# Last expert unit folded back by matmul, x kept in SBUF, units ending S, P, head norm split, routing trimmed

### Which function is being tuned?

```python
for l in range(DEPTH):                                   # DEPTH = 2
    h = rmsnorm(xp, norm1_g[l])
    q, k, v, u = project(h, w_in[l], q_norm_g[l], k_norm_g[l], pos_p)
    att = diff_finish(prompt_attention(q, k, v, lam), subln_g[l], lam_init)   # diff_finish: rmsnorm of each head
    cnv = conv_branch(u_ext, conv_w[l], conv_b[l], conv_ln_g[l], conv_ln_b[l])
    xp = xp + jnp.concatenate([att, cnv], axis=-1) @ w_out[l]
    xp = xp + hier_moe(rmsnorm(xp, norm2_g[l]), w_router_group[l], w_router_expert[l],
                       w_gate[l], w_up[l], w_down[l])
    ...                                                  # the same for xs, with paged caches

def hier_moe(h, w_rg, w_re, w_gate, w_up, w_down):
    ...                                                  # best group, then the best two of its four experts
    hg = jnp.einsum('nd,edf->nef', x, w_gate)
    hu = jnp.einsum('nd,edf->nef', x, w_up)
    act = jax.nn.silu(hg) * hu * gates[..., None].astype(x.dtype)
    y = jnp.einsum('nef,efd->nd', act, w_down)
```

### What was edited?

The units end with S and P in place of P and S. The last unit's rows are no longer added in HBM: TensorE turns that unit's one-hot token lists, multiplies them with the unit's rows, and VectorE adds the product to x, which GpSimd has loaded back from `x_rows` into SBUF. The next layer's norm reads x there and writes its normed copy elsewhere, ScalarE sums all squares, and outputs are stored from SBUF. The order of work in the last two units, the slots of the last unit's weights and the refills for the next layer change with it. The norm of a block's heads is cut in three parts spread over three items of the attention loop. In the routing the prefix counts take 3 matmuls for 6, the softmax exponentials are asked for once, and the split of the shares moves behind `order_ok`.

```diff
-KINDS = "SSPABABABPS"
+KINDS = "SSPABABABSP"
...
-        s = last_use.index(min(last_use))
+        s = min((s for s in range(SLOTS_MOE) if s != X_SLOT or last_unit_of(q) < LAST), key=lambda s: last_use[s])
...
# SyncE
-                sp.wait_ge(layer_go, l + 1)
-                for t in range(SAMPLE):
-                    sp.dma_start(x[:, t, :], from_prompt[t * P:(t + 1) * P, :]).then_inc(x_in[t], 16)
...
+                    for t in range(TILES):
+                        sp.wait_ge(x_in[t], l * 16 + 16)
+                        sp.dma_start(x_rows[t * P:t * P + rows_of[t], :], x[0:rows_of[t], t, :]).then_inc(x_out, 16)
...
-                    for s in sorted((3, 4, 5), key=lambda s: LAST_USE[s]):
+                    soon = [s for s in (4, 5, 3) if LAST_USE[s] < max(LAST_USE)]
+                    for s in soon:
                         layer_weights(s, l + 1)
...
-            sp.dma_start(o["y_prompt"].rearrange("b s d -> (b s) d"), x_rows[0:SEQ, :]).then_inc(final_out, 16)
+            for t in range(SAMPLE):
+                sp.wait_ge(x_in[t], DEPTH * 16 + 16)
+                sp.dma_start(y_prompt[t * P:(t + 1) * P, :], x[:, t, :]).then_inc(final_out, 16)
...
# TensorE: prefix counts
-                pe.matmul(bank[7][:, 0:width + EXPERTS], cs("before"), chosen, start=True, stop=True)
-                for later in range(1, TILES + 1):
-                    mm = pe.matmul(bank[7][:, later * EXPERTS:width + EXPERTS], ones, ...)
+                pe.matmul(bank[7][:, 0:width + EXPERTS], ones, by_four, start=True, stop=True)
+                pe.matmul(bank[7][:, width:width + EXPERTS], ones, chosen[:, 0:EXPERTS], start=False, ...)
+                pe.matmul(bank[7][:, 0:width], cs("before"), chosen, start=False, ...).then_inc(cum_ps, 1)
...
# TensorE: units
-                    if u == UNITS - 2:
-                        down(u, range(FC - 1))
-                        turn_hidden(u + 1)
-                        down(u, range(FC - 1, FC))
...
+                gate_or_up(LAST, 0, range(KC // 2))
+                turn_hidden(LAST - 1)
+                gate_or_up(LAST, 0, range(KC // 2, KC))
+                down(LAST - 1)
+                gate_or_up(LAST, 1)
+                hot_turned()
+                turn_hidden(LAST)
+                down(LAST)
...
+                for t in range(TILES):
+                    if t >= 2:
+                        pe.wait_ge(x_in[t - 2], l * 16 + 32)
+                    for j in range(2):
+                        mm = pe.matmul(bank[2 * ((t + 1) % 2) + j][0:rows_of[t], :],
+                                       hot_t[:, (t + 1) % TILES, 0:rows_of[t]], ye[:, LAST % 2, j * F:(j + 1) * F],
+                                       start=True, stop=True)
+                    mm.then_inc(fin_ps, 1)
...
# GpSimd
-                for e in range(UNITS):
+                for e in range(LAST):
...
-                pool.sem_inc(layer_go, 1)
+                pool.wait_ge(slot_used[X_SLOT], l * loads_of(X_SLOT) + loads_of(X_SLOT))
+                for t in range(TILES):
+                    pool.dma_start(x[0:rows_of[t], t, :], x_rows[t * P:t * P + rows_of[t], :]).then_inc(x_base, 16)
...
# VectorE
+                v.wait_ge(x_base, l * 16 * TILES + 16 * TILES)
+                for t in range(TILES):
+                    n = rows_of[t]
+                    v.wait_ge(fin_ps, l * TILES + t + 1)
+                    for j in range(2):
+                        xs = x[0:n, t, j * F:(j + 1) * F]
+                        last = tt(xs, xs, bank[2 * ((t + 1) % 2) + j][0:n, :], ALU.add)
+                    last.then_inc(x_in[t], 16)
...
-                    if n % 4 == 0 and n >= 4:
-                        finish_rows(n // 4 - 1)
+                    if n >= HEADS and n % HEADS == 0:
+                        scale_rows(n // HEADS - 1)
+                    if n >= HEADS and n % HEADS == 1:
+                        roots_of_rows()
+                    if n >= HEADS and n % HEADS == 2:
+                        finish_rows()
...
+                tt(by_two[:, 2 * EXPERTS:], chosen_after[:, EXPERTS:], chosen_after[:, 0:blocks], ALU.add)
+                tt(by_four, by_two[:, 2 * EXPERTS:], by_two[:, 0:blocks], ALU.add)
                 v.drain().then_inc(m_ok, 1)
...
                 v.tensor_copy(order_i[0:1, :], ranks[0:1, 3, :]).then_inc(order_ok, 1)
+                shares_of_tokens()
```

More of the change, by code:

```diff
@@ L95 @@
 SEGMENTS, RANK_AT = segments()
-ADDS = sum(len(parts) for parts in SEGMENTS)
+ADDS = sum(len(parts) for parts in SEGMENTS[:-1])
+LAST = UNITS - 1
+X_SLOT = SLOTS + 1
 def places_of(u):
@@ L131, in slot_plan @@
     for u in range(UNITS):
-        steps += [(u + 1, 0), (u + 1, 1)] * (u + 1 < UNITS) + [(u, 2)]
+        if u == LAST - 1:
+            steps += [(LAST, 0), (u, 2), (LAST, 1)]
+        else:
+            steps += [(u + 1, 0), (u + 1, 1)] * (u + 1 < UNITS) + [(u, 2)]
     last_use = [-1] * SLOTS_MOE
@@ L312, in hybrid_step @@
         xe_t = probs_flat.rearrange("p (s c n) -> p s c n", s=2, n=P)
+        hot_t = xe_t[:, 1 - LAST % 2, 3:8, :]
+        xn_t = w_last[:, :].rearrange("p (t n) -> p t n", t=SAMPLE)
+        xn_s = u_t[0:DEC, 2:4, BUF:]
         v_flat = v_rows[:, :, :].rearrange("p t n -> p (t n)")
@@ L393, in hybrid_step @@
         x_again = sem("x_again")
+        x_out = sem("x_out")
+        x_base = sem("x_base")
+        hot_ps = sem("hot_ps")
+        hot_t_ok = sem("hot_t_ok")
+        fin_ps = sem("fin_ps")
         page_in = [sem(f"page_in{s}") for s in range(8)]
@@ L679, in _ @@
                     load_heads(sp, l + 1)
-                    layer_weights(0, l + 1)
+                    for s in (3, 4, 5, 0):
+                        if s not in soon:
+                            layer_weights(s, l + 1)
                 sp.wait_ge(spill_ok, l + 1)
@@ L695, in _ @@
                         sp.sem_inc(tick, 1)
-            sp.wait_ge(layer_go, DEPTH + 1)
-            sp.dma_start(o["y_prompt"].rearrange("b s d -> (b s) d"), x_rows[0:SEQ, :]).then_inc(final_out, 16)
-            sp.dma_start(o["y_sample"].rearrange("b s d -> (b s) d"), x_rows[SEQ:TOK, :]).then_inc(final_out, 16)
-            sp.wait_ge(final_out, 32)
+            y_prompt = o["y_prompt"].rearrange("b s d -> (b s) d")
+            for t in range(SAMPLE):
+                sp.wait_ge(x_in[t], DEPTH * 16 + 16)
+                sp.sem_inc(tick, 1)
+                sp.dma_start(y_prompt[t * P:(t + 1) * P, :], x[:, t, :]).then_inc(final_out, 16)
+            sp.wait_ge(x_in[SAMPLE], DEPTH * 16 + 16)
+            sp.sem_inc(tick, 1)
+            sp.dma_start(o["y_sample"].rearrange("b s d -> (b s) d"), x[0:DEC, SAMPLE, :]).then_inc(final_out, 16)
+            sp.wait_ge(final_out, 16 * TILES)
             sp.wait_ge(u_out, DEPTH * 48)
@@ L950, in _ @@
                         values(n - 1)
-                    if n % 4 == 2 and n > 4:
-                        turn_o(n // 4 - 1)
+                    if n % HEADS == 3 and n > HEADS:
+                        turn_o(n // HEADS - 1)
                     if n == 5:
@@ L979, in sampled_norms @@
                     pe.wait_ge(dec_q, l + 1)
-                    pe.matmul(bank[5][:, 0:32], ones, o_dec[:, 1, :], start=True, stop=True).then_inc(dec_r, 1)
+                    pe.matmul(bank[5][:, 0:32], ones, o_dec[:, 1, :], start=True, stop=True).then_inc(dec_t, 1)
                 def project(t, ks):
@@ L1042, in _ @@
                 width = TILES * EXPERTS
-                pe.matmul(bank[7][:, 0:width + EXPERTS], cs("before"), chosen, start=True, stop=True)
-                for later in range(1, TILES + 1):
[L1045 to L1048, removed]
+                pe.matmul(bank[7][:, 0:width + EXPERTS], ones, by_four, start=True, stop=True)
+                pe.matmul(bank[7][:, width:width + EXPERTS], ones, chosen[:, 0:EXPERTS], start=False, stop=True,
+                          skip_group_check=True)
+                pe.matmul(bank[7][:, 0:width], cs("before"), chosen, start=False, stop=True,
+                          skip_group_check=True).then_inc(cum_ps, 1)
                 def early_list(u):
@@ L1053, in early_list @@
                     for t in range(TILES):
-                        mm = pe.matmul(bank[1][:, u * PAY:(u + 1) * PAY], hot[:, u % 2, t, :], pay[:, t, :],
+                        mm = pe.matmul(bank[1][:, u * PAY:u * PAY + 3], hot[:, u % 2, t, :], pay[:, t, 0:3],
                                        start=(t == 0), stop=(t == TILES - 1))
@@ L1139, in _, with hot_turned @@
                     unit_list(u)
[L1140 to L1147, removed]
-                    if u == UNITS - 2:
-                        down(u, range(FC - 1))
-                        turn_hidden(u + 1)
-                        down(u, range(FC - 1, FC))
-                    else:
-                        down(u)
+                def hot_turned():
+                    for t in range(TILES):
+                        dst = bank[5][:, t * P:(t + 1) * P] if t < SAMPLE else bank[4][:, 0:P]
```

(109 more changed lines are left out.)

139 lines of the change are left out of this document (62 added, 77 removed).

### What did one profiled run look like?

One profiled execution on the slowest core, in us unless ns is written; L12 is line 12 of the kernel. 1 busy time (PEld: TensorE's weight loads), 2 busy tenths in 40 slices (PEclk: granted clock), 3 DMA queues, 4 the chain that ended last, 5 costly groups with the idle time before them and its releaser, 6 DMA issues.

```text
span 1393.2 us, 17881 instructions
## 1 busy us (share of the span) xinstructions
PE 1190.3 (85%) x5908; PEld 537.4 (39%) x5908; DVE 559.3 (40%) x1152; ACT 260.4 (19%) x1094; POOL 205.8 (15%) x161
## 2 busy tenths in 40 slices
PE   4989996999678999889378999878996789998893
PEld 3444444445333333223143444454453333332231
DVE  4569966642462101100047699656324621010000
ACT  2003564221100000000010236433201000000000
POOL 0004751000010021110100056500000100211201
PEclk9989997799879999999769999867997799998997
DMA  9601552484277999997680035504842779999963
GB/s 300 246 1 60 151 163 68 122 302 196 108 295 279 401 389 396 393 393 270 217 266 0 1 98 161 174 8 140 310 170 108 302 260 398 386 396 395 391 232 82
DMA packets 104507, 314.54 MB, mean 226 GB/s; under 512 B 12489, under 2 KB 13059, under 8 KB 104349
## 3 DMA queue, kind: packets, MB, share of 16 engines
q1 hardware_dynamic: 90880, 281.10, 54.1%
q0 software_dynamic: 8032, 17.59, 5.1%
q10 hardware_dynamic: 5500, 14.67, 2.8%
HBM read 294.84 MB, written 33.87 MB: 236 GB/s over the span
## 4 chain that ended last, share of the span: by engine, by line
PE 59%; DVE 17%; DMA 14%; issue 3%; DVEq 3%; SPq 1%; ACT 0%; POOLq 0%; POOL 0%; ACTq 0%
PE pair L1092 11%; DMA ring<-in_w_gate 10%; PE pair L999 9%; PE bank L1092 8%; PE pair L1119 7%; PE pair L791 5%; PE pair L750 5%; DVE bank L1669 4%; PE bank L710 4%; DVE conv L1655 3%; DMA x_rows<-qk_t,rows_g 2%; PE bank L791 2%; PE pair L864 2%; DVE u_t L1554 2%; PE pair L867 1%
## 5 line engine op out<-in xcount | busy, mean ns | idle before, releaser
L1092 PE MATMUL bank<-ring,probs 128*32 128x512 f32 (+2 forms) x736 | 152.9, 642 | 26.0 <-DMA ring<-in_w_gate 26.0
L1092 PE MATMUL pair<-ring,probs 128*32 128x512 f32 (+2 forms) x832 | 163.7, 609 | 6.0 <-DMA ring<-in_w_gate 4.1
L1119 PE MATMUL pair<-ring,v_rows 128*32 128x512 f32 (+2 forms) x704 | 141.9, 594 | 1.9 <-DVE qk_t L2101 1.9
L1554 DVE TENSOR_TENSOR probs<-bank,vec_g 128x512 f32<-128x512 f32 x44 | 28.3, 686 | 285.7 <-PE bank L710 285.7
L791 PE MATMUL pair<-ring,feat 128*128 128x512 f32 (+1 forms) x320 | 137.2, 609 | 1.6 <-ACT v_rows L1265 1.6
L750 PE MATMUL pair<-feat,ring 128*128 128x512 f32 x256 | 119.9, 632 | 9.1 <-DVE u_t L1554 8.1
L1513 POOL DMA_INDIRECT x_rows<-qk_t,rows_g x38 | 57.6, 1517 | 455.3 <-DVE qk_t L2101 309.5
L1669 DVE SCALAR_TENSOR_TENSOR bank<-u_t,conv_w,bank 128x512 f32<-128x512 f32 x142 | 107.2, 755 | 11.4 <-issue 0.9
L1502 POOL DMA_INDIRECT qk_t<-xn_rows,rows_g x22 | 23.9, 1086 | 411.3 <-DVE rows_g L2005 349.7
L1092 PEld LDWEIGHTS bank<-ring,probs 128*32 128x32 f32 (+2 forms) x736 | 45.4, 129 | 99.9 <-issue 73.2
L1092 PEld LDWEIGHTS pair<-ring,probs 128*32 128x32 f32 (+2 forms) x832 | 51.9, 126 | 81.2 <-issue 76.8
(11 more groups left out here) (285 smaller groups left out, 1644.9 us busy)
## 6 DMA issues: line engine op xcount, KB each, us to landing
ring<-in_w_gate SPq DMA_DIRECT2D x26, 2048.0 KB, 20.1
ring<-in_w_down SPq DMA_DIRECT2D x24, 2048.0 KB, 21.9
ring<-in_w_up SPq DMA_DIRECT2D x22, 2048.0 KB, 18.7
ring<-in_w_in SPq DMA_DIRECT2D x10, 2048.0 KB, 14.1
x<-in_cache_k SPq DMA_DIRECT2D x64, 256.0 KB, 3.3
x<-in_cache_v SPq DMA_DIRECT2D x64, 256.0 KB, 2.8
w_last<-in_w_gate SPq DMA_DIRECT2D x4, 2048.0 KB, 9.6
x<-in_w_up SPq DMA_DIRECT2D x4, 2048.0 KB, 19.5
```

Of the source, the lines that this page charges most:

```text
L1092: mm = pe.matmul(bank[2 + 2 * b + j][rows, :], xe_t[:, b, k, rows], slots[s][:, k * F:(k + 1) * F], start=(k == 0), stop=(k == KC - 1))
L1119: mm = pe.matmul(bank[j][rows, :], hid_t[:, b, k, rows], slots[s][:, k * D + j * F:k * D + (j + 1) * F], start=(k == 0), stop=(k == FC - 1))
L1554: return v.tensor_tensor(out, in0, in1, op)
```

### What were the times without the change?

| | us |
|---|---|
| median of 3 runs (1391.1 to 1395.38) | 1394.11 |
| the profiled execution's own time | 1395.06 |
| its span in the profile | 1393.2 |
| TensorE matmul busy (85% of the span) | 1190.3 |
| VectorE busy (40%) | 559.3 |
| ScalarE busy (19%) | 260.4 |
| GpSimd busy (15%) | 205.8 |

### Did it help?

Run time went down by 4.0%.

The kernel after takes 1336.78 us (median of 4 runs, 1335.4 to 1339.63) beside 1393.62 us for the kernel before (4 runs): a ratio of 0.9596, 95% interval 0.9573 to 0.9619, so 57 us less. The profiled execution after has a span of 1334.0 us.

A forecast was written before the change was run, and what follows sets the result against it. Expert weights bound it up to about 617 us, then TensorE to the last down, then DMA latency. Savings of 16 + 7 + 8 + 2 = 33 us gave 1361 us, range 1345 to 1379.

The forecast's parts named there:

- the head norm I count as nothing: Norm of the attention heads: its change was given no gain in the sum of 33 us.
- 13 to 16 us more: Between layers: time the norm takes once x stands, as from reload to matmul in the kernel before.
- The reload: Layer's end: unit 9's single add and the reload of x were to run under the last unit's up and down.
- some 12 us after the last down: Layer's end: x complete after ten matmuls of 8.9 us with VectorE's adds behind them.
- The term for the gap between the layers: Last down of layer 0 to the next layer's matmuls: 26 us instead of 42, 16 us saved.
- The tail: End of layer 1: stores from SBUF end 14 to 15 us behind the last down instead of 21.7, 7 us saved.
- The end of the units: Last expert units, S ahead of P: the wait for a second gate moves back; 4 us each layer, 8 together.
- The routing: Routing: counts fall from 2.01 us to about half, shares delay the first lists; 1 us each layer, 2 in the sum.

### Why was the prediction wrong?

The direction was right and the size was not: 33 us were forecast and 57 measured (1393.62 to 1336.78 us), because the sum counted only the end of the expert stage and the routing. Of the 59.2 us between the two profiled spans the terms of that sum gave 21.5, the attention stages 27.5, layer 0's start 4.3 and the projections 5.8. Why the projections are shorter is not shown.

**The main cause was counted as nothing.** The prediction said "the head norm I count as nothing". This was its failed step. The norm over each block of attention heads is work of VectorE. Cutting it in three parts, with TensorE's transposing of the finished heads moved one item of the attention loop later, took 22 us by itself, within 6.4, on the kernel before, and putting it back into one piece in the kernel after cost 17 us, within 6 (25.1 us between the profiled spans). The attention stages went from 91.9 and 94.9 us to 79.8 and 82.0 us with this part alone, and the whole change brought them to 79.4 and 79.9. VectorE does as much work as ever there; what counts is that a norm of 5.9 us stood in one piece ahead of the softmax weights of the next item, for which TensorE waited 5.72 us. The prediction gave no reason for counting it as nothing; VectorE is busy only 40% of the span, but TensorE waited for it. The larger part of the cost is the clock's: in layer 0 TensorE's granted clock was 1.00 ahead of this wait, 0.63 in the 13.5 us behind it and 0.50 in the next 18.2 us, and of the 12.1 us that layer 0's attention lost with the split alone, 9.1 were TensorE's busy time (73.84 to 64.77 us for the same matmuls) and 3.0 its idle time. With only the later turn, and the norm whole, the gain was 4 us. In that run layer 1's clock rose as well (0.77 to 0.87) though the 5.72 us wait stayed, so how far the clock hangs on this one wait stays open.

**The start of a layer was not in the sum.** The diff also moves all squares of the layer's first norm to ScalarE, so that VectorE has only scalings and features left. Alone, on the kernel before, this took 14 us, within 4.3; the traces show 4.7 us at layer 0's start and 4.2 us at layer 1's. For layer 1's start the prediction had the norm take "13 to 16 us more", as in the kernel before, where the first projection matmul (716.37 us) came 11.8 us behind the end of the reload (704.55) and 16.2 us behind ScalarE's first square (700.13). In the kernel after it took 15.7 us behind the completed x, of which 4.8 us passed before VectorE's first operation of the next layer.

**The reload was not hidden.** The last unit but one, unit 9, is a single expert in the kernel after; its rows are still added in HBM, and x is loaded back behind that add. The prediction had x stand "some 12 us after the last down", with the single's add and the reload under the last unit. It stood 16.9 us after it in layer 0 and 13.3 us in layer 1. In layer 0 the add of unit 9 took 9.26 us from its issue, the reload is issued behind it at 652.26 us, and VectorE waited 5.97 us for it. The term for the gap between the layers was therefore 9.8 us and not 16. The clock added to it: the last six products, behind that wait, took 7.21 us at a granted clock of 0.76, and 5.51 us at 1.00 in layer 1. With unit 9's rows not added at all, x stood 11.4 us after the last down, with 8.92 us for the ten products where 8.9 were predicted: the products and adds of this term were sized right, and the overlap failed, since the add and the reload were longer than the work that was to hide them.

**The tail came out near, in part by luck.** The span ended 15.6 us after the last down, where 14 to 15 were forecast: 6.2 us saved against 7. But the reload was not hidden here either: VectorE waited 4.05 us for it, and with unit 9's rows not added the span ended 13.7 us after the last down.

**The end of the units: about the forecast size, through another reason.** 4 us a layer were forecast. Between the two traces the expert units are 0.7 and 4.5 us shorter, but this stage differs from trace to trace: it took 280.3 to 285.3 us in the five kernels that end pair, single, and 275.2 to 279.7 us in the three that end single, pair, on the mean of all layers 282.5 against 277.0. The reading behind the forecast was wrong: 21.96 us of the chain of waits, read as TensorE's wait for the pair's gate weights, is the load's whole time from issue to landing; TensorE worked through most of it and waited 6.51 us for this load, and all its waits for gate weights in both layers were 30.1 us before and 23.4 us after. The larger part of the order single, pair lies in the adds: with pair, single and all else as changed the kernel took 22 us more, and of the 23.6 us between the profiled spans 15.4 lay behind the last downs, where two adds then stood in front of the reload.

**The routing gave nothing that the traces show.** 2 us were forecast; the stage took 1.0 us more in layer 0 and 1.3 us less in layer 1. No run has this part alone.

### What carries over to other kernels?

On an engine that takes its work in the order of the program, as VectorE did here with the norm and the weights behind it, look for a long chain of small operations that stands ahead of what the bounding engine needs next, whatever the engine's busy share: cut it in parts and put the urgent work between them. Where TensorE is the one that waits, count the slower matmuls behind the wait as well as its length: here they made 9.1 of 12.1 us. A row of the chain of waits that is a DMA gives the transfer's time and not the idle time of the engine that it releases; the bracket behind the engine's own row in the timeline does.

### What did the runs show of the hardware?

An indirect add of a unit's rows into HBM took 4.3 to 10.4 us from issue to landing in the chains of waits of all runs (6.11 to 9.26 us in the kernel after). The reload behind it, five transfers issued by GpSimd, landed 10 us after its first issue (652.26 to 662.2 us), and with pair, single 15.3 us after it (662.22 to 677.5). The ten matmuls that bring the last unit's rows to tokens took 8.92 us where nothing held them up, as the 7.13 us of eight in the last down had promised. TensorE's granted clock, 1.00 ahead of a wait of 5.72 us without a matmul, was 0.63 over the 13.5 us behind it, in which a second wait of 2.90 us lay, and 0.50 over the next 18.2 us. At a layer's turn VectorE stood 4.82 us and TensorE 3.94 us with no releaser that the profile shows; what fills that time stays open.
